# A two-block decoder layer: prologue, layer norm with mixing, output rows, turn into the second half, and weight slots rebuilt

### What is the reference?

```python
mod = (silu(c) @ w_ada + b_ada).reshape(B, 6, D)       # 6 vectors of 2048: shift, scale, gate for each half
h = rmsnorm(x, pre_norm1_g) * (1 + scale1) + shift1
u, v, q_lat, kv_lat, k_pe, g_a, g_b = split(h @ w_in)
v = layernorm(gelu(v), gm_ln_g, gm_ln_b)
mixed = einsum('bnpgd,gqp->bnqgd', v, w_s * causal) + b_s   # per chunk of 128 positions and group of 128 channels
y_a = (gelu(u) * mixed) @ w_branch_a
y_b = mla_attention(q_lat, kv_lat, k_pe) @ w_branch_b
x = x + gate1 * rmsnorm((sigmoid(g_a) * y_a + sigmoid(g_b) * y_b) @ w_out, post_norm1_g)
h = rmsnorm(x, pre_norm2_g) * (1 + scale2) + shift2         # second half
up = causal_dwconv(h @ w_up)                                # width 3, 2 * 5632 channels
x = x + gate2 * rmsnorm((silu(up_gate) * up_val) @ w_down, post_norm2_g)
```

### What does the change do?

- Prologue: the eight ada loads come in pairs (shift and scale of the same four column groups), the first v block's load comes third and holds a slot of its own; x goes through four buffers, is normalised whole and transposed by column group, and six v groups accumulate in six PSUM banks as the pairs come.
- Layer norm: the sums of v and of its square are taken with each v group, the norms are made in two halves, and the mixing of four tiles lies in the end of the v stage and of four in the u stage. u is kept whole in `mrg`, and its product with the mixed v follows.
- Output rows: VectorE scales a tile in the next tile's turn; the transposes come as two batches of four tiles, one after tile 6 and one within up, whose first cells go by f first.
- Slots: in the first block v, u, a, b and up 0 to 11 rotate over two slots, and ada 8 to 23 use the third; their pieces sit at fixed places (`PIECES_FROM`), 20 to 23 of them in the up stage.
- up has its work buffers twice; conv history goes through `halo` in every cell; the order of the rows of down and the release of the next block's inputs change; the last norm of the first block is done for all tiles at once.

```diff
+PIECES_FROM = {8: 20, 9: 32, 10: 44, 11: 56, 12: 68, 13: 80, 14: 92, 15: 104, 16: 116, 17: 136, 18: 148, 19: 160,
+               20: 208, 21: 224, 22: 240, 23: 256}
+GROUP0 = {"v": 0, "u": 32, "a": 64, "b": 128, "up": 192}
+
+
+def modulation_pieces(g):
+
+    return [(j, kc) for j, g0 in PIECES_FROM.items() if 0 <= g - g0 < 4 for kc in range(4 * (g - g0), 4 * (g - g0) + 4)]
+
+
+def modulation_total(g):
+
+    return next((j for j, g0 in PIECES_FROM.items() if g == g0 + 6), None)
+
...
+    tags = [("ada", 4), ("ada", 0), ("v", 0, 0), ("ada", 5), ("ada", 1), ("ada", 6), ("ada", 2), ("ada", 7), ("ada", 3)]
+    slots = [0, 1, 2, 0, 1, 0, 1, 0, 1]
+    rest = []
     for blk in range(NB):
         for kind, n in (("v", 4), ("u", 4), ("a", 8), ("lat", 2), ("pair", 8), ("b", 8), ("wo", 4), ("up", 22)):
-            for j in range(n):
-                yield kind, blk, j
-                if blk == 0 and (kind, j) in ADA_AFTER:
-                    yield "ada", ADA_AFTER[kind, j]
+            rest.extend((kind, blk, j) for j in range(n) if (kind, blk, j) != ("v", 0, 0))
         for oq in range(4):
-            for k0, kn in down_cuts(blk, oq):
-                yield "dn", blk, oq, k0, kn
+            rest.extend(("dn", blk, oq, k0, kn) for k0, kn in down_cuts(blk, oq))
+    after = {("v", 0, 2): 8, ("v", 0, 3): 9, ("u", 0, 1): 10, ("u", 0, 2): 11, ("a", 0, 0): 12, ("a", 0, 1): 13,
+             ("a", 0, 3): 14, ("a", 0, 4): 15, ("a", 0, 5): 16, ("b", 0, 1): 17, ("b", 0, 2): 18, ("b", 0, 3): 19,
+             ("up", 0, 3): 20, ("up", 0, 5): 21, ("up", 0, 7): 22, ("up", 0, 9): 23}
+    beside = {("v", 0), ("u", 0), ("a", 0), ("b", 0)}
+    for tag in rest:
+        two = tag[:2] in beside or (tag[:2] == ("up", 0) and tag[2] <= 11)
+        last = {x: n for n, x in enumerate(slots)}
+        slots.append(min(range(2 if two else 3), key=lambda x: last[x]))
+        tags.append(tag)
+        if tag in after:
+            tags.append(("ada", after[tag]))
+            slots.append(2)
+    return list(zip(tags, slots))
...
-    xn = [scr[:, 8192:10240], scr[:, 10240:12288]]
+    xn2 = [big[:, 4096 * n:4096 * n + 2048] for n in range(NTT)]
+    xs0 = [mrg[:, 4 * i:4 * i + 4, :].rearrange("p k t -> p (k t)").bitcast(F32) for i in range(4)]
-    tmpb = [scr[:, 10240:10752], scr[:, 11264:11776]]
+    uT = mrg
-    junkv = scr[:, 10240:12288]
+    junkv = [ptx[:, 0:512], ptx[:, 512:1024]]
-    hb = [scr[:, 2080 * i:2080 * i + 2052].bitcast(F32) for i in range(2)]
-    yb = [scr[:, 4160 + 1024 * i:5184 + 1024 * i].bitcast(F32) for i in range(2)]
-    sgb = scr[:, 6208:6720]
+    hb = [[scr[:, 1032 * (2 * p + gv):1032 * (2 * p + gv) + 1028].bitcast(F32) for gv in range(2)] for p in range(2)]
+    yb = [[scr[:, 4128 + 1024 * (2 * p + gv):5152 + 1024 * (2 * p + gv)].bitcast(F32) for gv in range(2)] for p in range(2)]
+    sgb = [scr[:, 8224 + 512 * p:8736 + 512 * p] for p in range(2)]
...
+    def up_cells(blk):
+
+        yield from ((f, 0) for f in range(4))
+        yield from ((f, 1) for f in range(4))
+        for f in range(4, FC):
+            yield f, 0
+            yield f, 1
...
+        def first_columns():
+
+            wv = weights("v", 0, 0)
+            ring.over(6, 2)
+
+            def columns(kc):
+                bank = ring.take()
+                pv = psum["turn0", kc] = open_bank(bank).bitcast(BF16)
+                if kc == 0:
+                    e.wait_ge(*pool_c.at("ident"))
+                for n in range(NTT):
+                    if kc == 0:
+                        e.wait_ge(*dve_x.at("scaled", "first", n))
+                    ins = e.transpose(out=pv[:, n * 128:(n + 1) * 128], in_=A3[:, n, kc * 128:(kc + 1) * 128], identity=ident[:, :])
+                ins.then_inc(*group.inc("turn0", kc))
+                bank.free = dve_x.at("turn0", kc) if kc % 2 else act_x.at("turn0", kc)
+
+            for p in range(4):
+                for j in (4 + p, p):
                     bank = ring.take()
                     out = psum["ada", j] = open_bank(bank)
-                    e.wait_ge(*dve_g.at("piece", j, KC - 1))
-                    if j == 8:
-                        e.wait_ge(*pool_c.at("onef"))
-                    acc = acca[j % 2]
+                    e.wait_ge(*w_at("ada", j))
+                    wa = weights("ada", j)
                     for oc in range(4):
-                        ins = e.matmul(out[:, oc:oc + 1], lhsT=acc[:, oc * 128:(oc + 1) * 128], rhs=onef[:, 0:1], start=True, stop=True)
+                        for kc in range(KC):
+                            ins = e.matmul(out[:, oc:oc + 1], lhsT=wa[:, kc, oc * 128:(oc + 1) * 128], rhs=scb[:, kc:kc + 1],
+                                           start=(kc == 0), stop=(kc == KC - 1))
                     ins.then_inc(*group.inc("ada", j))
-                    bank.free = dve_g.at("total", j)
-
-        def ada_bg(j):
-            later.modulation(j)
-
-        def turn(site, blk, i, src, b, ready):
-            for half in range(2):
-                bank = banks[2 * b + half]
-                pv = open_bank(bank).bitcast(BF16)
-                if half == 0:
-                    e.wait_ge(*ready)
-                    if site == "first" and i == 0:
-                        e.wait_ge(*pool_c.at("ident"))
-                for k in range(8):
-                    kc = half * 8 + k
-                    ins = e.transpose(out=pv[:, k * 128:(k + 1) * 128], in_=src[:, kc * 128:(kc + 1) * 128], identity=ident[:, :])
-                ins.then_inc(*group.inc("turn", site, blk, i, half))
-                bank.free = act_x.at("turn", site, blk, i) if half == 0 else dve_x.at("turn", site, blk, i)
-
-        e.wait_ge(*act_c.at("silu"))
-        for j in range(8):
-            bank = ring.take()
-            out = psum["ada", j] = open_bank(bank)
-            e.wait_ge(*w_at("ada", j))
-            wv = weights("ada", j)
-            for oc in range(4):
-                for kc in range(KC):
-                    ins = e.matmul(out[:, oc:oc + 1], lhsT=wv[:, kc, oc * 128:(oc + 1) * 128], rhs=scb[:, kc:kc + 1],
-                                   start=(kc == 0), stop=(kc == KC - 1))
-            ins.then_inc(*group.inc("ada", j))
-            bank.free = dve_c.at("add", j)
-
-        for i in range(NTT):
-            turn("first", 0, i, xn[i % 2], i % 2, dve_x.at("scaled", "first", i))
+                    bank.free = dve_c.at("add", j)
+                columns(4 * p)
+                columns(4 * p + 1)
+                if p == 0:
+                    e.wait_ge(*w_at("v", 0, 0))
+                for kc in range(4 * p, 4 * p + 4):
+                    e.wait_ge(*(dve_x.at("turn0", kc) if kc % 2 else act_x.at("turn0", kc)))
+                    for n in range(6):
+                        ins = e.matmul(banks[n].ap, lhsT=hT[:, n, kc, :], rhs=wv[:, kc, :], start=(kc == 0), stop=(kc == KC - 1))
+                        if kc == KC - 1:
+                            psum["v", 0, 0, n] = banks[n].ap
+                            ins.then_inc(*group.inc("v", 0, 0, n))
+                            banks[n].free = act_v.at(0, 0, n)
+                    if kc < 4 * p + 2:
+                        columns(kc + 2)
+            for n in (6, 7):
+                v_group(0, 0, n)
+
...
+                    if j == 0:
+                        e.wait_ge(*h1_in[n % 2].at(n))
+                    v_group(blk, j, n)
+                    if j == 3 and n >= 6:
+                        mix(blk, 2 * n - 12)
+                        mix(blk, 2 * n - 11)
-        def mixing(blk):
-            for n in range(NTT):
-                for q4 in range(4):
-                    bank = banks[4 * (n % 2) + q4]
-                    out = psum["mix", blk, n, q4] = open_bank(bank)
-                    if q4 == 0:
-                        e.wait_ge(*dve_m.at("norm", blk, n))
-                    for k in range(4):
-                        g = q4 * 4 + k
-                        ins = e.matmul(out[:, k * 128:(k + 1) * 128], lhsT=A3[:, n, g * 128:(g + 1) * 128],
-                                       rhs=WmT[:, g, :], start=True, stop=True)
-                    ins.then_inc(*group.inc("mix", blk, n, q4))
-                    bank.free = dve_m.at("mixed", blk, n, q4)
...
+                    if 1 <= 2 * g + t <= 4:
+                        mix(blk, 2 * g + t + 3)
...
                 part(2, n)
                 part(3, n)
-                if n >= 1:
-                    turn("second", blk, n - 1, xn[(n - 1) % 2], (n - 1) % 2, dve_x.at("scaled", "second", blk, n - 1))
-            turn("second", blk, NTT - 1, xn[(NTT - 1) % 2], (NTT - 1) % 2, dve_x.at("scaled", "second", blk, NTT - 1))
+                if n == 6:
+                    turn_rows(blk, 0)
+        def turn_rows(blk, q):
+
+            for c in range(8):
+                bank = banks[c % 4]
+                pv = psum["turn2", blk, q, c] = open_bank(bank).bitcast(BF16)
+                for kk in range(2):
+                    kc = 2 * c + kk
```

(297 more changed lines are left out.)

497 lines of the change are left out of this document (185 added, 312 removed).

### What does the profiler show before the change?

How to read it: one execution, slowest core, us unless ns; L and a number is a source line. 1 busy time by engine, 2 the same in 40 slices (tenths; PEclk the granted TensorE clock), 3 DMA queues, 4 the chain that set the end, 5 groups by cost and what they waited for, 6 DMA issues and landing times.

```text
span 4731.8 us, 62841 instructions; the slowest of 8 cores (4698.8 to 4731.8 us)
## 1 busy us (share of the span) xinstructions
PE 4253.1 (90%) x23034; PEld 2070.1 (44%) x23034; DVE 1777.3 (38%) x3122; ACT 1501.0 (32%) x2709; POOL 111.4 (2%) x209
## 2 busy tenths in 40 slices
PE   1569898999988999999957999999999799999996
PEld 1334344554433444444423444566544344444442
DVE  0344435544355555520013202443222555555002
ACT  0331332440034444410123101566501444444000
POOL 0000000000000000000000000000000000000000
PEclk9979999999999999999987999999999899999998
DMA  9555773135555333334562333101343633433344
GB/s 174 122 95 97 148 159 65 35 83 114 116 156 113 75 72 78 77 62 78 118 183 64 72 74 63 25 18 26 72 81 72 182 72 72 82 79 61 76 100 142
DMA packets 46441, 432.17 MB, mean 91 GB/s; under 512 B 5152, under 2 KB 5184, under 8 KB 19136
## 3 DMA queue, kind: packets, MB, share of 16 engines
q0 software_dynamic: 25488, 328.22, 36.9%
q1 hardware_dynamic: 20656, 99.93, 6.1%
HBM read 718.57 MB, written 37.77 MB: 160 GB/s over the span
## 4 chain that ended last, share of the span: by engine, by line
PE 78%; DMA 10%; DVE 5%; ACT 3%; issue 2%; SPq 0%; DVEq 0%; POOL 0%; ACTq 0%; POOLq 0%
PE ps L691 25%; PE ps L707 11%; PE ps L496 9%; PE ps L507 8%; PE ps L476 4%; PE ps L444 3%; PE ps L630 3%; PE ps L656 2%; PE ps L615 2%; PE ps L616 2%; DMA sb_wslot<-w_ada 2%; PE ps L544 2%; DMA out<-sb_scr 2%; PE ps L573 1%; PE ps L582 1%
## 5 line engine op out<-in xcount | busy, mean ns | idle before, releaser
L691 PE MATMUL ps<-sb_mrg,sb_wslot 128*128 128x512 bf16 x5632 | 1218.8, 380 | 0.6 <-ACT sb_scr L944 0.5
L691 PEld LDWEIGHTS ps<-sb_mrg,sb_wslot 128*128 128x128 bf16 x5632 | 551.6, 98 | 667.3 <-issue 5.1
L1316 DVE SCALAR_TENSOR_TENSOR sb_scr<-sb_scr,sb_cols 128x512 f32<-128x512 f32 x704 | 528.7, 751 | 543.5 <-ACT sb_scr L944 505.6
L496 PE MATMUL ps<-sb_big,sb_wslot 128*128 128x512 bf16 x2048 | 475.3, 386 | 37.4 <-DMA sb_wslot<-w_ag 24.0
L507 PE MATMUL ps<-sb_big,sb_wslot 128*128 128x512 bf16 x2048 | 462.9, 379 | 0.0
L707 PE MATMUL ps<-sb_wslot,sb_big 128*128 128x512 bf16 x2048 | 455.1, 379 | 0.0
L943 ACT ACTIVATE sb_scr<-ps 128x512 f32<-128x512 f32 x352 | 210.7, 599 | 676.5 <-PE ps L691 295.5
L496 PEld LDWEIGHTS ps<-sb_big,sb_wslot 128*128 128x128 bf16 x2048 | 202.5, 99 | 286.2 <-issue 56.4
L707 PEld LDWEIGHTS ps<-sb_wslot,sb_big 128*128 128x128 bf16 x2048 | 200.5, 98 | 242.1 <-issue 0.8
L507 PEld LDWEIGHTS ps<-sb_big,sb_wslot 128*128 128x128 bf16 x2048 | 200.4, 98 | 241.6
L855 ACT ACTIVATE sb_scr<-ps 128x512 f32<-128x512 f32 x128 | 76.5, 597 | 700.5 <-PE ps L496 700.3
(11 more groups left out here) (208 smaller groups left out, 3963.5 us busy)
## 6 DMA issues: line engine op xcount, KB each, us to landing
sb_wslot<-w_up POOLq DMA_DIRECT2D x44, 2048.0 KB, 12.6
sb_wslot<-w_ada POOLq DMA_DIRECT2D x24, 2048.0 KB, 17.1
sb_wslot<-w_down POOLq DMA_DIRECT2D x28, 1408.0 KB, 9.4
sb_scr<-x SPq DMA_DIRECT2D x32, 1024.0 KB, 6.9
sb_wslot<-w_uv POOLq DMA_DIRECT2D x16, 2048.0 KB, 16.1
sb_wslot<-w_ag POOLq DMA_DIRECT2D x16, 2048.0 KB, 14.7
sb_wslot<-w_bg POOLq DMA_DIRECT2D x16, 2048.0 KB, 13.5
sb_wslot<-w_out POOLq DMA_DIRECT2D x8, 2048.0 KB, 12.9
```

The costliest lines, as they stand in the source:

```text
L496: ins = e.matmul(pg, lhsT=wv[:, kc, 256 + oc * 128:256 + (oc + 1) * 128], rhs=h[:, :, kc, :], start=(kc == 0), stop=(kc == KC - 1))
L691: ins = e.matmul(out, lhsT=wv[:, kc, c0:c0 + 128], rhs=mrg[:, kc, t * 512:(t + 1) * 512], start=(kc == 0), stop=(kc == KC - 1))
L1316: ins = e.scalar_tensor_tensor(out=yb[gv], in0=hb[gv][:, tap + t * 512:tap + 512 + t * 512], scalar=cols[:, C_CW + 88 * tap + ch:C_CW + 88 ...
```

### How fast was the old version?

| what | value |
|---|---|
| time, median | 4732.4 us |
| profiled execution: its time, its span (slowest core) | 4733.3 us, 4731.8 us |
| TensorE (PE) busy | 4253.1 us, 90% |
| VectorE (DVE) busy | 1777.3 us, 38% |
| ScalarE (ACT) busy | 1501.0 us, 32% |
| chain that ended last | PE 78%, DMA 10%, DVE 5%, ACT 3%, issue 2% |
| mean granted TensorE clock of that core | 0.964 of full speed |

### Faster or slower?

Run time went down by 0.8%.

The changed kernel takes 0.992 of the time before (95% interval 0.991 to 0.994): 4695 us against 4732 us, where 4543 us was forecast. The median over all executions, 5166 us, lies on some in which one die ran at a lower clock; all comparisons here leave such dies out.

What follows compares the result with a forecast made beforehand. The prediction took TensorE to bound the kernel, with the change acting where it idles. Gains of 269 us less 80 us lost in the first block's up gave 4543 us, between 4465 and 4630.

Steps and rivals of the forecast that it cites:

- The up stage loses 20 us four times: First block's up: late-issued ada 20 on leaves TensorE waiting for the total, 20 us lost four times, plus 80.
- Output rows gain 20 us in each block and a wait of 15 more in the first: 55 us: Output rows: shorter VectorE and ScalarE chain per tile, minus 20 in each block, minus 15 for w_out in the first.
- The stretch of 170 us: Output rows before the change: 170 us, said to hold 113 us of matmuls and 15 of transposes.
- The first quarter of v ends at 150 us: Prologue: nine back-to-back weight loads (113 us), x and last pair's work end v's first quarter at 150, not 208: minus 58.
- Two slots and a place of its own for the modulation save 22 us in branch a: First block's branch a: 265 us against 225 of matmuls; transposes and totals stay, so minus 22.
- The prediction's way to a slower kernel: First block's branch loads late beside ada, 13 us on some 25; row chain gains nothing; up stalls: 4840 us; slower 0.03.
- Mixing in v and u saves 53 and 36 us, the second block's v 27: Interleaved mixing and fewer weight waits: minus 53 first block, minus 36 second; second block's v, ScalarE freed: minus 27.

### Why was the prediction wrong?

The main cause of the small gain: the change took about 130 us out of the other stages and put 94 us of new waits of TensorE into the first block's up stage. The last four modulation loads were moved there, each issued only when a slot's weights had been read, which is the moment at which VectorE, working in order, begins to need that load. VectorE waited 22 to 23 us for it, could not serve the conv meanwhile, and TensorE waited 23 to 24 us, four times. With VectorE's pieces moved 28 us later and nothing else changed, TensorE's wait there fell from 93.9 to 4.0 us and the kernel from 0.992 to 0.9745 of the time before.

- *The up stage loses 20 us four times.* Right in mechanism and nearly in size: 23 to 24 us each, 94 us and not 80. This was the one loss in the sum. What was wrong is the other side: the gains were put at 269 us, and without the four waits the stages gained about 130.
- *Output rows gain 20 us in each block and a wait of 15 more in the first: 55 us.* The failed step, and the largest: about 4 us came in the second block and, with the pieces moved later, the first block's output rows and up took 782 us against 781 before (about 10 us of it work on the modulation that the change had moved there). The stretch of 170 us from which the 20 were read reaches 16 us into up; TensorE's waits in it were 28.5 us, and that for w_out, put at 15, was 6.1. The chain of VectorE and ScalarE per tile did shorten, to about 7.5 us for the first tiles from 11.6, as the prediction had it. But it then met the two row buffers: each store of a tile takes 8 to 9 us and the next is issued only after it, so tiles come 9 us apart. And the waits moved: before, TensorE waited 28.5 us in the second block for normalised tiles; after, it waits 17 us for the evacuation of transposes (15 of them in the first batch) and 11 us more for ScalarE, held by the last tile's store. That rests on the two traces; more row buffers were not tried.
- *The first quarter of v ends at 150 us.* It ended at 183. The nine weight loads, put at 12.6 us each, were right as a floor, but the rows of x, sharing the transfer engines with them, landed 15 us apart. The first transposes need all eight rows; until the last was normalised at 96 us the two rotating slots stood full, and no load was issued for 65 us (44 to 109 us). With x put ahead of the third load, u began 12 us sooner on the six cores whose clock was full; but the first quarter of v still ended there at about 171 us, so the estimate of 150 was about 20 us short besides.
- *Two slots and a place of its own for the modulation save 22 us in branch a.* They cost 3. A modulation load issued just ahead of a branch's load made that one land after 31 us (median), and one slot's matmuls last 27.6. Once it also held the branch's load back in the in-order queue, 23 us beyond the moment when its slot was free, and TensorE waited 23.1 us there. With the order of the two turned the branch's loads landed after 19 us, and branch a took 247 us instead of 263 (medians of the eight cores). The prediction's way to a slower kernel named the late loads, and its sum left them out; the 4840 us of that way do not follow from its terms, which (13 us on 25 loads, and none of the slots' and the rows' gains) come to about 4960.
- *Mixing in v and u saves 53 and 36 us, the second block's v 27.* In the first block 44 came. In the second, v, mixing and u gained 40 of 63: TensorE waited 57.6 us in one piece for the masked mixing weights, which overwrite the last block's results and so come only after its last addition at 2498 us; the last 13 us of the wait are their transfer (11) and masking (2). That a wait stays was foreseen, but at about half its length. No run isolates it.

So the direction was right and the size was not: each gain was the waits taken away, with too little asked of what would end next.

### What carries over to other kernels?

When a background load is placed, write down three times: when the slot or order lets it be issued, how long two loads in one queue take, and when the first in-order engine needs it; if the last is not later than the sum of the others, move the use, not the load. Where two loads leave together, issue first the one whose reader has nothing else to do; in an in-order queue the other holds it back twice, by its own transfer and by the wait for its own slot. When a chain per tile is shortened, look next at the stores and buffers of the same tile before counting the gain.

### What did the runs show of the hardware?

Loads of one queue landed one behind the other. On core 1, of two loads of 2 MB issued 0.5 us apart in the branch a stage, the first landed after 14 to 18 us and the second after 30 to 34, and turning the order of a branch's and a modulation load swapped the two times.

Two queues with work at the same time shared the transfer engines by packets, not by bytes. From 10 to 85 us of the changed kernel (core 1: packets, MB, share of the 16 engines) the queue of the weight loads and that of x moved:

```profile
q0 software_dynamic: 687, 10.21, 79.4%
q1 hardware_dynamic: 686, 4.96, 20.4%
```

The packets of x are the smaller ones, so its rows, 1 MB each, landed 15 us apart, one to each weight load; in the kernel with x first, with no weight load under way, they landed about 3 us apart. The Trainium skill, page "DMA: Bandwidth & Descriptors", section "Queues, rings and completion order", says that an engine goes round the queues packet by packet; the trace agrees: 687 packets of the one against 686 of the other.

TensorE's granted clock fell while it stood. After a wait of 23.8 us in the first block's up stage the eight matmuls of the total took 1.84 us at a granted clock of 0.50 (the 1.2 GHz level); without the wait they took 1.02 us at 1.00. That is little beside the wait itself: with the pieces moved later the stretch from the first up cell on was 94 us shorter, and 90 of them are the waits.
